# Moving adaLN modulation steps of a two-layer hybrid trunk into the attention loop (8 cores of Trainium2)

## The chip, the cores and the metric

The kernel runs on the 8 cores of one Trainium2 chip. Every core does the same program on its own share of the batch, with no exchange between cores: two context sequences of 256 tokens and one sample sequence of 1024 tokens, 1536 tokens in all. The metric is the device time of the slowest core in microseconds (us).

## What is computed

Two layers run over the tokens. In each layer a conditioning vector first makes six modulation vectors (adaLN): `m = silu(cond) @ w_ada[l] + b_ada[l]`, 1024 by 6144, split into shift, scale and gate for the mixer (sh1, sc1, g1) and for the FFN (sh2, sc2, g2). Context tokens use one constant condition, sample tokens their own, so on a core the product has two rows.

```python
h = rms_norm(x, norm1_g[l]) * (1 + sc1) + sh1
p_pool, p_q, p_k, p_v, p_uv = split(h @ w_in[l])
y = concat([pool branch, differential attention, spatial-gating branch]) @ w_out[l]
x = x + g1 * y
h2 = rms_norm(x, norm2_g[l]) * (1 + sc2) + sh2
gate, up = split(h2 @ w_ffn_in[l])
x = x + g2 * ((silu(gate) * up) @ w_ffn_out[l])
```

Differential attention is the difference of two softmaxes per head (4 heads); the sample tokens also see 256 cached keys and values. After layer 1 there is a final rms_norm.

## The kernel before, in words

The activations stay on chip as feature-major tiles X (float32) and HY (bfloat16), 8 blocks of 128 features by 3 tiles of 512 tokens. Tile 0 holds the context tokens. Weights come in pieces of 256 columns (512 KB as bfloat16) into RING, four slots used in turn; `load_piece` (L331) queues one DMA on POOL's queue, which waits until the slot's last reader is done. The order of the `load_piece` calls is the order of the transfers.

Everything is written by hand into one program list per engine (`Sched.add`, L65); line 159 is the helper that emits all of them, so in the trace nearly every row has L159, and rows are told apart by their tiles. Each engine runs its list in order. Waits are worked out from what each operation reads and writes. The PSUM banks 0 to 7 are resources: whoever writes a bank waits for its earlier readers.

`ada_steps(l)` (L426) is a generator with 24 steps. Step j loads piece j of `w_ada[l]`, runs 8 matmuls of the two condition columns (SCT) against the piece into bank 7, lets ACT copy the 2 x 256 result into MROW, runs two small PE transposes of MROW into the same bank, and lets DVE add the bias and write two columns of MOD (L438). The next step's first matmul writes bank 7 and so waits for that DVE add. Steps 4 to 7 give sc1 and steps 0 to 3 sh1, which the first norm needs; g1 is in steps 8 to 11, sh2 and sc2 in 12 to 19, g2 in 20 to 23.

The order of the work around the change, for layer l:

- Before layer 0, eight steps of `ada_steps(0)` run; the remaining 16 are handed to `layer(0)` as `ada_cur` (L1015). Layer 1 gets an empty iterator.
- First norm and first products (L587 to 591): pool, q and half of k, one token tile at a time.
- From `tokmajor_k(0)` (L606) to the attention: token-major k, the pooling sums on DVE (L633 to 640), the other half of k, v with the score bounds (`bstep`), the gelu and gating branch. `ada_more(4)` stands in it four times (L607, L643, L648, L716), the 16 remaining steps in layer 0 and nothing in layer 1.
- Attention (L808 to 888): 12 units, one after the other. Four short ones (context, one per head) have 2 key chunks, eight long ones (sample, head by half) have 10. In a unit, chunk kc has `scores(kc)`, two score products into banks 0 and 1 for even kc and 2 and 3 for odd kc, then one exp on ACT, then `pv(kc)`, four matmuls into banks 4 to 7. `scores` runs one chunk ahead. `stage1` (L820) ends a unit on DVE: in long units four copies out of banks 4 to 7, two reciprocals, two products and a combination; in short ones it reads the banks directly. `stage2` (L838) normalises the unit before: it runs in the next unit after chunk 5 (long) or 1 (short), with an ACT square, a PE matmul into bank 3, ACT Ln and Exp, and a DVE product into HY.
- After `stage2` of the last unit, `ada_more(24)` (L891) drains whatever `ada_cur` still holds (nothing before), then w_out (L903 to 906).
- FFN: norm 2 with the first two column pairs (L925 to 939), then nine column pairs jp = 2 to 10 (L941 to 956). Ahead of each pair, `ada_next` (L942) runs three steps of `ada_steps(1)` for jp below 8 and two after, all 24 in layer 0 and none in layer 1. Then the FFN output.

Of the kernel before, what the change touches and what calls it, by code (L numbers as in the profile page):

```python
# [8 lines left out]
AF = mybir.ActivationFunctionType  # L9
# [15 lines left out]
PIECE = 256  # L25
# [132 lines left out]
def I(name, *a, **kw):  # L158
    return lambda e: getattr(e, name)(*a, **kw)  # L159
# [10 lines left out]
def build_program(taps=None, stop=None):  # L170
    nc = bass.Bass("TRN2", target_bir_lowering=False)
    S = Sched(nc)

    def CK(name):
        if stop == name:
            raise _Stop()
# [45 lines left out]
    IDF = sb("IDF", [128, 128], F32)  # L222
# [9 lines left out]
    SCT = sb("SCT", [128, 8, 2], BF16)  # L232
    MOD = sb("MOD", [128, 2, 48, 2], F32)
# [18 lines left out]
    MROW = sb("MROW", [2, 256], F32)  # L252
# [30 lines left out]
    PS = nc.alloc_psum_tensor("PS", [128, 8, 512], F32)  # L283
# [3 lines left out]
    bankR = [Res(f"bank{i}", excl=True) for i in range(8)]  # L287
    ringR = [Res(f"ring{i}") for i in range(RING_SLOTS)]
    ringD = [S.dsem(f"dring{i}") for i in range(RING_SLOTS)]
    constR = Res("consts")  # L290
# [12 lines left out]
    mrowR = Res("mrow")  # L303
    modR = [Res("mod0"), Res("mod1")]
    svR = Res("sv")
    miscR = Res("misc")
# [70 lines left out]
    for a in range(2):  # L377
        S.add("pe", I("transpose", PS[:, 6, a * 128:(a + 1) * 128], SV[:, a * 128:(a + 1) * 128], IDF[:]),
              reads=[constR], writes=[bankR[6]])
    S.add("dve", I("tensor_copy", out=SVT[:], in_=PS[:, 6, 0:256]), reads=[bankR[6]], writes=[svR])  # L380
    S.add("act", I("activation", out=SCT[:].rearrange("p k c -> p c k"),
                                        in_=SVT[:, 0:16].rearrange("p (c k) -> p c k", c=2), func=AF.Silu),
          reads=[svR], writes=[miscR])
    lv = TMPF[:, 0, :].rearrange("p (l b two n) -> p l b two n", l=2, b=2, two=2)
    S.add("dve", I("tensor_tensor", out=TMPF[:, 1, 0:256].rearrange("p (l b n) -> p l b n", l=2, b=2),
                                           in0=lv[:, :, :, 0, :], in1=lv[:, :, :, 1, :], op=ALU.mult),
          reads=[constR], writes=[tmpR[1]])
# [3 lines left out]
    for l in range(2):  # L391
# [3 lines left out]
              reads=[miscR], writes=[miscR])  # L395
        S.add("dve", I("tensor_scalar", out=GSUB[:, l:l + 1], in0=SVT[:, 60 + l:61 + l],
                                                    scalar1=1.0 - lam_init(l), scalar2=None, op0=ALU.mult),
              reads=[svR], writes=[miscR])

    for c in range(12):  # L400
        b = c % 2
        S.add("sp", I("dma_start", out=STG[:, b, :], in_=xin[c * 128:(c + 1) * 128, :]),
              writes=[stgR[b]], dsem=stgD[b])
        for half in range(2):
            bk = 2 * b + half
            for kk in range(4):
                k = half * 4 + kk
                S.add("pe", I("transpose", PS[:, bk, kk * 128:(kk + 1) * 128],
                                                                          STG[:, b, k * 128:(k + 1) * 128], IDF[:]),
                      reads=[stgR[b], constR], writes=[bankR[bk]])  # L410
# [4 lines left out]
            if eng == "dve":  # L415
                S.add("dve", I("tensor_copy", out=dst, in_=src), reads=[bankR[bk]],
                      writes=[xR[half * 4 + i][t] for i in range(4)])
            else:
                S.add("act", I("activation", out=dst, in_=src, func=AF.Copy), reads=[bankR[bk]],
                      writes=[xR[half * 4 + i][t] for i in range(4)])  # L420

    def ada(l):
        for _ in ada_steps(l):
            pass

    def ada_steps(l):  # L426
        for j in range(24):
            slot, sres = load_piece(wrows(w_ada[l], j * PIECE))
            for k in range(8):
                S.add("pe", I("matmul", PS[0:2, 7, 0:PIECE], SCT[:, k, :], slot[:, k, :], start=(k == 0), stop=(k == 7)),  # L430
                      reads=[sres, miscR], writes=[bankR[7]])
            S.add("act", I("activation", out=MROW[:, 0:PIECE], in_=PS[0:2, 7, 0:PIECE], func=AF.Copy),
                  reads=[bankR[7]], writes=[mrowR])
            for i in range(2):
                S.add("pe", I("transpose", PS[:, 7, 256 + 2 * i:258 + 2 * i], MROW[:, i * 128:(i + 1) * 128], IDF[0:2, 0:2]),
                      reads=[mrowR, constR], writes=[bankR[7]])
            a0 = 2 * j
            S.add("dve", I("tensor_tensor", out=MOD[:, l, a0:a0 + 2, :], in0=PS[:, 7, 256:260].rearrange("p (a c) -> p a c", c=2),  # L438
                           in1=SVT[:, 128 + 48 * l + a0:130 + 48 * l + a0].unsqueeze(2).to_broadcast([128, 2, 2]), op=ALU.add),
                  reads=[bankR[7], svR], writes=[modR[l]])  # L440
            for (AA, goff, moff, jdone) in ((A1, 16, 8, 7), (A2, 32, 32, 19)):
                if j == jdone:
                    S.add("dve", I("scalar_tensor_tensor", out=AA[:, l, :, :], in0=MOD[:, l, moff:moff + 8, :], scalar=1.0,
                                   in1=SVT[:, goff + 8 * l:goff + 8 * l + 8].unsqueeze(2).to_broadcast([128, 8, 2]),
                                   op0=ALU.add, op1=ALU.mult), reads=[modR[l], svR], writes=[modR[l]])
            if j < 23:
                yield j
# [73 lines left out]
    def layer(l, ada_cur=iter(())):  # L521
        def ada_more(n):
            for _ in range(n):
                next(ada_cur, None)

        S.fence([r for hh in qR for r in hh] + [r for hh in kR for r in hh] + kcR + vR + [r for uu in uR for r in uu]
                + ppR + [paR, pbR])
        S.add("dve", I("memset", PP[:, :, :], 0.0), writes=ppR)

        for cc in range(2):  # L530
            S.add("sp", I("dma_start", out=STG[:, cc, 0:512], in_=ck[l, cc * 128:(cc + 1) * 128, :]),
                  writes=[stgR[cc]], dsem=stgD[cc])
            S.add("pool", I("dma_start", out=VT[:, cc, :], in_=cv[l, cc * 128:(cc + 1) * 128, :]),
                  writes=[vR[cc]], dsem=cvD[cc])
        for cc in range(2):
            for h in range(4):
                S.add("pe", I("transpose", PS[:, 6 + cc, h * 128:(h + 1) * 128],
                                                              STG[:, cc, h * 128:(h + 1) * 128], IDF[:]),
                      reads=[stgR[cc], constR], writes=[bankR[6 + cc]])
# [64 lines left out]
                      reads=[stgR[b]], writes=[outR], dsem=outD[b])  # L604

        tokmajor_k(0, k0slot, k0res)  # L606
        ada_more(4)  # L607

        Wd = PADW

# [29 lines left out]
        pool_finish(1, PA, PB, paR, pbR)  # L640

        CK(f"pool{l}")
        ada_more(4)  # L643
        slot, sres = load_piece(wrows(W, 768 + 256))
        for hh in range(2):
            fm_group(slot, sres, hh * 128, 8, hy_rhs, hy_res, ev_qk(KT, kR, 2 + hh, kcol))
        tokmajor_k(1, slot, sres)
        ada_more(4)  # L648
        CK(f"qk{l}")
        grp = (  # L650
            dict(qa=0, qn=512, ka=1280, kn=512, qres=lambda h: [qR[h][0]], kres=lambda h: [kR[h][0]]),
# [42 lines left out]
        for hp in range(2):  # L694
            slot, sres = load_piece(wrows(W, 1280 + hp * 256))
            for c in range(12):
# [11 lines left out]
                if c < 4:  # L708
                    b = c % 2
# [3 lines left out]
                                                                     in_=STG[:, b, 0:256]),  # L713
                          reads=[stgR[b]], writes=[outR], dsem=outD[b])

        ada_more(4)  # L716
        CK(f"v{l}")
        bstep()
        slot, sres = load_piece(wrows(W, 1792))
# [130 lines left out]
        for U in units:  # L850
            h, nkc, u = U["h"], U["nkc"], U["u"]

            def scores(kc):
                sbk = (kc % 2) * 2
                for (o0, w, qcol, kcol, vch) in U["halves"]:
                    kcs = slice(kcol + kc * 128, kcol + (kc + 1) * 128)
                    qcs = slice(qcol, qcol + w)
                    S.add("pe", I("matmul", PS[:, sbk, o0:o0 + w], KT[0:64, h, kcs], QT[0:64, h, qcs], start=True, stop=True),
                          reads=U["kres"] + U["qres"], writes=[bankR[sbk]])
                    S.add("pe", I("matmul", PS[:, sbk + 1, o0:o0 + w], KT[64:128, h, kcs], QT[64:128, h, qcs], start=True, stop=True),  # L860
                          reads=U["kres"] + U["qres"], writes=[bankR[sbk + 1]])
                eb = (kc % 4) * 2
                S.add("act", I("activation", out=EB[:, eb:eb + 2, :], in_=PS[:, sbk:sbk + 2, :], func=AF.Exp, scale=0.125, bias=NBA[:, 2 * u:2 * u + 1]),
                      reads=[bankR[sbk], bankR[sbk + 1], nbaR[u]], writes=[ebR[eb], ebR[eb + 1]])

            def pv(kc):
                for br, (bo, bz) in enumerate(((B_O1, B_Z1), (B_O2, B_Z2))):
                    eb = (kc % 4) * 2 + br
                    for hi_, (o0, w, qcol, kcol, vch) in enumerate(U["halves"]):
                        vc = vch[kc]  # L870
                        S.add("pe", I("matmul", PS[:, bo, o0:o0 + w], VT[:, vc, h * 128:(h + 1) * 128], EB[:, eb, o0:o0 + w],
                                      start=(kc == 0 and hi_ == 0), stop=(kc == nkc - 1 and hi_ == len(U["halves"]) - 1)),
                              reads=[vR[vc], ebR[eb]], writes=[bankR[bo]])
                    S.add("pe", I("matmul", PS[:, bz, :], ONES[:], EB[:, eb, :], start=(kc == 0), stop=(kc == nkc - 1)),
                          reads=[miscR, ebR[eb]], writes=[bankR[bz]])

            flush_at = min(5, nkc - 1)
            scores(0)
            for kc in range(nkc):
                if kc + 1 < nkc:  # L880
                    scores(kc + 1)
                pv(kc)
                if kc == flush_at and pending is not None:
                    stage2(pending)
                    pending = None
            stage1(U)
            pending = U
# [18 lines left out]
                fm_group(slot, sres, mm * 128, 8, hy_rhs, hy_res, resid_evac(2)(pc * 2 + mm))  # L906

        CK(f"wout{l}")
        ada_it = ada_steps(l + 1) if l + 1 < 2 else iter(())

        def ada_next(n):
            for _ in range(n):
                next(ada_it, None)
# [25 lines left out]
                    ffn_evac(j, t, bg, bu)  # L939
        CK(f"norm2{l}")  # L940
        for jp in range(2, 11):  # L941
            ada_next(3 if jp < 8 else 2)  # L942
            gslot, gres = load_piece(wrows(w_fi[l], jp * 256))
            uslot, ures = load_piece(wrows(w_fi[l], DFF + jp * 256))
            for jj in range(2):
                j = jp * 2 + jj
                for k in range(8):
                    for t in range(NT):
                        S.add("pe", I("matmul", PS[:, t, :], gslot[:, k, jj * 128:(jj + 1) * 128], HY[:, k, tile(t)], start=(k == 0), stop=(k == 7)),
                              reads=[gres, hyR[k][t]], writes=[bankR[t]])  # L950
                for k in range(8):
                    for t in range(NT):
                        S.add("pe", I("matmul", PS[:, 3 + t, :], uslot[:, k, jj * 128:(jj + 1) * 128], HY[:, k, tile(t)], start=(k == 0), stop=(k == 7)),
                              reads=[ures, hyR[k][t]], writes=[bankR[3 + t]])
                for t in range(NT):
                    ffn_evac(j, t, t, 3 + t)

        CK(f"ffnin{l}")
        for _ in ada_it:
            pass  # L960
        for pc in range(4):
# [191 lines left out]
```

How the kernel before makes its waits and increments, by code:

```python
    def emit(self, eng, e):  # L135
        cnt = 0
        for op in self.ops[eng]:
            for d in op.waits:
                if d.dsem is not None:
                    e.wait_ge(d.dsem.sem, d.dcount)
                else:
                    e.wait_ge(self.sems[d.eng], d.sigcount)
            ins = op.fn(e)
            if op.dsem is not None:
                ins.then_inc(op.dsem.sem, 16)
            elif op.sig:
                ins.then_inc(self.sems[eng], 1)
# [906 lines left out]
        @block.sync  # L1054
        def _(e):
            S.emit("sp", e)
            for d in final_waits:
                e.wait_ge(d.sem, d.count)
```

## Time and profile before

| what | us |
|---|---|
| median of the runs shown | 2257.87 |
| lowest of the runs shown | 2255.98 |
| the profiled execution, its own time | 2252.8 |
| its span (first to last instruction of the slowest core) | 2251.2 |
| TensorE busy in it | 1599.2 (71%) |
| VectorE (DVE) busy | 785.9 (35%) |
| ScalarE (ACT) busy | 622.9 (28%) |

All durations come from the one profiled execution of the slowest core, core 7. PE is TensorE, POOL is GpSimd, SP the queue engine of the other transfers. Times in rows are counted from the start of the span. A timeline row has start, duration, engine, line, operation, output and input tiles, shape and count, and in brackets the idle time before it and what ended it. A window row has, for a stretch, the busy time of each engine with its count of instructions, then the granted TensorE clock (1.00 is 2.4 GHz, 0.50 is 1.2 GHz), the share of DMA time and the rate.

### The profile page before, as it was taken

Reading aid. Unit: us, or ns where it says so; the run is one execution under the profiler, and the core shown is the slowest. Engines: PE = TensorE matmul, PEld = TensorE weight load, DVE = VectorE, ACT = ScalarE, POOL = GpSimd, SP = SyncE. Lnnn points to the kernel's source line nnn. Section 1 sums busy time; section 2 is a strip of 40 time slices with the busy share of each in tenths; the row PEclk is TensorE's granted clock in tenths of the full one; section 3 lists DMA queues with packets and bytes.
Section 4 is the critical chain, followed back from the end, with each engine's and each line's share of the span. In section 5 each row is a group of like instructions: output and inputs, shape, how many; then the busy total and the mean of one; then the engine's idle time right before and its main releaser. Section 6 shows DMA issues by size and latency. Waiting matters only on the chain.

```text
span 2251.2 us, 21008 instructions; the slowest of 8 cores (2235.4 to 2251.2 us)
## 1 busy us (share of the span) xinstructions
PE 1599.2 (71%) x7134; PEld 707.6 (31%) x7134; DVE 785.9 (35%) x1140; ACT 622.9 (28%) x900; POOL 143.6 (6%) x171
## 2 busy tenths in 40 slices
PE   3676364447768778889997656446777779999973
PEld 2322152222213223344443125222222324444432
DVE  1233532545654321111112475255555331111123
ACT  1242012236651421111002412235662331111013
POOL 2101001000000011111000000100000000000000
PEclk9687687659988778999998788757998879999986
DMA  8705351300002057656433030200000213333312
GB/s 164 108 1 73 48 94 25 42 0 0 1 0 33 5 66 94 80 76 87 53 43 43 0 47 29 38 10 1 0 0 10 28 24 52 47 47 37 51 28 100
DMA packets 158951, 94.99 MB, mean 42 GB/s; under 512 B 5760, under 2 KB 154880, under 8 KB 158848
## 3 DMA queue, kind: packets, MB, share of 16 engines
q0 software_dynamic: 148432, 74.82, 26.6%
q1 hardware_dynamic: 10416, 18.83, 2.6%
q8 instruction: 60, 0.98, 0.2%
q14 instruction: 43, 0.35, 0.1%
HBM read 157.96 MB, written 10.49 MB: 75 GB/s over the span
## 4 chain that ended last, share of the span: by engine, by line
PE 55%; DVE 21%; ACT 9%; issue 7%; DMA 5%; SPq 1%; DVEq 1%; POOL 0%; ACTq 0%; POOLq 0%
PE PS L159 55%; DVE TMPF L159 12%; DVE ARENA L159 4%; DVE NBS L159 3%; ACT SQ L159 2%; DMA STG<-xin 2%; ACT XB L159 2%; ACT TMPF L159 1%; ACT ARENA L159 1%; DVE POOLED L159 1%; DMA RING<-w_ada 1%; ACT L159 1%; DMA yout<-STG 1%; DVE ST L159 1%; DVE HY L159 1%
## 5 line engine op out<-in xcount | busy, mean ns | idle before, releaser
L159 PE MATMUL PS<-HY,RING 128*128 128x512 bf16 x3072 | 747.4, 404 | 109.1 <-ACT HY L159 77.5
L159 PEld LDWEIGHTS PS<-HY,RING 128*128 128x128 bf16 x3072 | 310.0, 102 | 534.7 <-issue 224.1
L159 PE MATMUL PS<-ARENA 64*128 64x512 bf16 (+3 forms) x768 | 226.3, 410 | 87.2 <-DVE TMPF L159 51.6
L159 DVE TENSOR_TENSOR ARENA<-PS,XB 128x512 bf16<-128x512 f32 x132 | 87.8, 688 | 434.6 <-PE PS L159 415.7
L159 PE MATMUL PS<-ARENA,RING 128*128 128x512 bf16 x1056 | 228.7, 379 | 2.2 <-DVE ARENA L159 1.3
L159 ACT ACTIVATE XB<-PS 128x512 bf16<-128x512 f32 x164 | 93.6, 596 | 480.9 <-PE PS L159 306.1
L159 ACT ACTIVATE ARENA<-PS,NBA 128x1024 bf16<-128x1024 f32 x176 | 193.1, 1112 | 89.5 <-PE PS L159 89.3
L159 DVE SCALAR_TENSOR_TENSOR X<-PS,MOD,X 128x512 f32<-128x512 f32 x96 | 66.2, 744 | 250.7 <-PE PS L159 250.7
L159 PE MATMUL PS<-ARENA,ONES 128*128 128x512 bf16 x352 | 152.9, 434 | 0.0
L159 PEld LDWEIGHTS PS<-ARENA,RING 128*128 128x128 bf16 x1056 | 103.2, 98 | 127.5 <-issue 3.6
L159 PEld LDWEIGHTS PS<-ARENA 64*128 64x128 bf16 (+1 forms) x768 | 59.4, 102 | 256.1 <-issue 239.1
L159 PE MATMUL PS<-RING,HY 128*128 128x256 bf16 x704 | 97.0, 303 | 55.6 <-DMA RING<-w_in 37.3
L159 PE MATMUL PS<-SQ,ONES 128*128 128x512 bf16 x144 | 65.1, 465 | 95.1 <-ACT SQ L159 90.5
L159 ACT ACTIVATE SQ<-X 128x512 bf16<-128x512 f32 x120 | 69.6, 623 | 203.2 <-PE PS L159 149.9
L159 PE MATMUL PS<-RING,SCT 128*2 128x256 bf16 x384 | 69.5, 342 | 53.8 <-DVE MOD L159 44.7
L159 DVE RECIPROCAL TMPF<-TMPF 128x512 f32<-128x512 f32 x32 | 107.0, 3343 | 0.0
L159 PEld LDWEIGHTS PS<-RING,HY 128*128 128x128 bf16 x704 | 75.0, 108 | 76.4 <-issue 61.0
L159 DVE TENSOR_TENSOR TMPF<-X,RSTD 128x512 f32<-128x512 f32 x96 | 61.8, 685 | 105.4 <-ACT RSTD L159 105.4
L335 POOL DMA_DIRECT2D RING<-w_ffn_in x44 | 38.5, 874 | 920.8 <-PE PS L159 920.5
L159 DVE TENSOR_REDUCE NBS<-PS 128x2 f32<-128x1024 f32 (+2 forms) x32 | 60.5, 1891 | 62.9 <-PE PS L159 62.8
L159 ACT ACTIVATE ARENA<-PS 128x512 bf16<-128x512 f32 (+1 forms) x44 | 25.4, 598 | 185.4 <-DVE X L159 116.7
L159 ACT ACT_TABLE_LOAD x30 | 38.5, 1283 | 134.1 <-PE PS L159 54.6
(91 smaller groups left out, 1035.8 us busy)
## 6 DMA issues: line engine op xcount, KB each, us to landing
RING<-w_ada POOLq DMA_DIRECT2D x48, 512.0 KB, 8.0
RING<-w_ffn_in POOLq DMA_DIRECT2D x44, 512.0 KB, 6.1
RING<-w_in POOLq DMA_DIRECT2D x18, 512.0 KB, 8.6
RING<-w_ffn_out POOLq DMA_DIRECT2D x16, 512.0 KB, 5.7
STG<-xin SPq DMA_DIRECT2D x12, 512.0 KB, 5.2
yout<-STG SPq DMA_DIRECT2D x12, 512.0 KB, 2.6
RING<-w_out POOLq DMA_DIRECT2D x8, 512.0 KB, 10.0
RING<-w_ffn_out POOLq DMA_DIRECT2D x8, 384.0 KB, 4.8
```

What stands on the lines that cost most here:

```text
L159: return lambda e: getattr(e, name)(*a, **kw)
L335: S.add("pool", lambda e, d=dst[:, 0:nk, 0:ncols], s=src_ap: e.dma_start(out=d, in_=s), writes=[ringR[i]], dsem=ringD[i])
```

## The change

The bank of the steps becomes a variable, 7 by default and 3 inside the attention loop. The four `ada_more(4)` calls ahead of the attention go. In the loop each unit runs three steps after `pv(1)`: `ada_att(3)` takes 12 steps from `ada_cur` (layer 0's 8 to 19) in the four short units, then the 24 steps of layer 1 in the eight long ones. Layer 0's last four steps come out of the `ada_more(24)` that already stood behind the attention. The calls in the FFN then find both iterators empty. In layer 1 nothing is left to issue at any of these places, before or after.

```diff
+    ada_bank = {"b": 7}
     def ada_steps(l):
...
-                S.add("pe", I("matmul", PS[0:2, 7, 0:PIECE], ...), reads=[sres, miscR], writes=[bankR[7]])
+                S.add("pe", I("matmul", PS[0:2, ada_bank["b"], 0:PIECE], ...), reads=[sres, miscR], writes=[bankR[ada_bank["b"]]])
...
+        ada_it = ada_steps(l + 1) if l + 1 < 2 else iter(())
+        att_taken = {"n": 0}
+
+        def ada_att(n):
+            for _ in range(n):
+                if att_taken["n"] < 12:
+                    att_taken["n"] += 1
+                    next(ada_cur, None)
+                else:
+                    next(ada_it, None)
...
         tokmajor_k(0, k0slot, k0res)
-        ada_more(4)
...
         CK(f"pool{l}")
-        ada_more(4)
...
         tokmajor_k(1, slot, sres)
-        ada_more(4)
...
-        ada_more(4)
         CK(f"v{l}")
...
                 pv(kc)
+                if kc == 1:
+                    ada_bank["b"] = 3
+                    ada_att(3)
+                    ada_bank["b"] = 7
                 if kc == flush_at and pending is not None:
...
-        ada_it = ada_steps(l + 1) if l + 1 < 2 else iter(())
...
         for jp in range(2, 11):
-            ada_next(3 if jp < 8 else 2)
+            if jp < 6:
+                ada_more(1)
+            ada_next(1)
...
         CK(f"ffnin{l}")
+        ada_more(24)
         for _ in ada_it:
             pass
```

## Rows read from the trace of the kernel before

**Rows 1.** The page, busy time of each engine over the span.

```profile
PE 1599.2 (71%) x7134; PEld 707.6 (31%) x7134; DVE 785.9 (35%) x1140; ACT 622.9 (28%) x900; POOL 143.6 (6%) x171
```

**Rows 2.** Windows: ahead of attention, attention, w_out to FFN output; layer 0, then 1.

```profile
201.44:468.29 266.85, 128.92 (x770) 80.73 (x771) 107.73 (x207) 51.92 (x97) 22.68 (x23) 0.70 0.39 54
1314.23:1510.89 196.66, 99.19 (x610) 64.33 (x611) 104.91 (x190) 46.31 (x81) 8.70 (x7) 0.74 0.16 27
468.29:683.70 215.41, 145.23 (x573) 43.65 (x573) 119.41 (x102) 123.11 (x134) 0.00 (x0) 0.83 0.00 1
1510.89:1722.56 211.67, 142.08 (x572) 43.34 (x573) 119.42 (x102) 122.50 (x132) 0.00 (x0) 0.85 0.00 1
683.70:1087.54 403.84, 343.13 (x1512) 149.52 (x1513) 85.43 (x152) 79.73 (x138) 42.81 (x50) 0.88 0.50 64
1722.56:2058.22 335.66, 296.32 (x1273) 125.57 (x1272) 80.53 (x125) 72.00 (x114) 21.79 (x25) 0.93 0.31 39
```

**Rows 3.** PE timeline ahead of the attention, layer 0 (the last row: layer 1).

```profile
212.02 0.34 PE L159 MATMUL PS<-IDF,MROW 2*128 2x2 f32 x2 [3.73 <-ACT MROW L159]
212.78 1.87 PE L159 MATMUL PS<-RING,SCT 128*2 128x256 bf16 x8 [0.41 <-DVE MOD L159]
...
216.14 1.86 PE L159 MATMUL PS<-RING,SCT 128*2 128x256 bf16 x8 [0.48 <-DVE MOD L159]
...
255.01 1.87 PE L159 MATMUL PS<-RING,SCT 128*2 128x256 bf16 x8 [29.27 <-DVE MOD L159]
...
1349.00 0.59 PE L159 MATMUL PS<-XB,PM 128*128 128x512 bf16 x1 [16.85 <-DVE TMPF L159]
```

**Rows 4.** PE timeline in the FFN of layer 0, and a window in it.

```profile
828.92 13.92 PE L159 MATMUL PS<-HY,RING 128*128 128x512 bf16 x50
...
885.32 1.03 PE L159 MATMUL PS<-RING,SCT 128*2 128x256 bf16 x8
...
887.70 1.03 PE L159 MATMUL PS<-RING,SCT 128*2 128x256 bf16 x8 [0.48 <-DVE MOD L159]
...
1012.88 10.96 PE L159 MATMUL PS<-HY,RING 128*128 128x512 bf16 x50
...
829.00:835.00 6.00, 6.00 (x15) 2.14 (x16) 0.16 (x1) 0.00 (x0) 0.78 (x1) 0.50 1.17 157
```

**Rows 5.** Timeline of a short unit of layer 0: PE, then DVE.

```profile
489.17 0.59 PE L159 MATMUL PS<-ARENA 128*128 128x256 bf16 x2 [5.73 <-DVE TMPF L159]
...
492.54 0.63 PE L159 MATMUL PS<-SQ,ONES 128*128 128x512 bf16 x1
...
484.77 3.36 DVE L159 RECIPROCAL TMPF<-PS 128x512 f32<-128x512 f32 x1
```

**Rows 6.** PE timeline of long units of layer 0 (the first row: the first long one).

```profile
520.93 0.38 PE L159 MATMUL PS<-SQ,ONES 128*128 128x512 bf16 x1 [0.84 <-ACT SQ L159]
...
549.83 0.38 PE L159 MATMUL PS<-ARENA 128*128 128x512 bf16 x1 [1.31 <-DVE TMPF L159]
...
552.18 0.83 PE L159 MATMUL PS<-ARENA 64*128 64x512 bf16 x3
...
560.05 0.38 PE L159 MATMUL PS<-SQ,ONES 128*128 128x512 bf16 x1 [2.33 <-ACT SQ L159]
```

**Rows 7.** DVE timeline of the same long unit: stage1 of the unit before, first and last.

```profile
547.73 2.48 DVE L159 COPY TMPF<-PS 128x512 f32<-128x512 f32 x4 [5.24 <-PE PS L159]
...
558.43 0.75 DVE L159 SCALAR_TENSOR_TENSOR TMPF<-TMPF,LAM 128x512 f32<-128x512 f32 x1
```

**Rows 8.** PE timeline at the end of the attention of layer 0.

```profile
682.18 0.59 PE L159 MATMUL PS<-SQ,ONES 128*128 128x512 bf16 x1 [12.06 <-ACT SQ L159]
683.70 16.60 PE L159 MATMUL PS<-HY,RING 128*128 128x512 bf16 x66 [0.93 <-ACT TMPF L159]
```

**Rows 9.** The page, DMA issues: size of one, median us to landing.

```profile
RING<-w_ada POOLq DMA_DIRECT2D x48, 512.0 KB, 8.0
...
RING<-w_out POOLq DMA_DIRECT2D x8, 512.0 KB, 10.0
```

More of the change, by code:

```diff
@@ L429, in ada_steps @@
             for k in range(8):
[L430 to L433, printed above, removed]
+                S.add("pe", I("matmul", PS[0:2, ada_bank["b"], 0:PIECE], SCT[:, k, :], slot[:, k, :], start=(k == 0), stop=(k == 7)),
+                      reads=[sres, miscR], writes=[bankR[ada_bank["b"]]])
+            S.add("act", I("activation", out=MROW[:, 0:PIECE], in_=PS[0:2, ada_bank["b"], 0:PIECE], func=AF.Copy),
+                  reads=[bankR[ada_bank["b"]]], writes=[mrowR])
             for i in range(2):
-                S.add("pe", I("transpose", PS[:, 7, 256 + 2 * i:258 + 2 * i], MROW[:, i * 128:(i + 1) * 128], IDF[0:2, 0:2]),
-                      reads=[mrowR, constR], writes=[bankR[7]])
+                S.add("pe", I("transpose", PS[:, ada_bank["b"], 256 + 2 * i:258 + 2 * i], MROW[:, i * 128:(i + 1) * 128], IDF[0:2, 0:2]),
+                      reads=[mrowR, constR], writes=[bankR[ada_bank["b"]]])
             a0 = 2 * j
-            S.add("dve", I("tensor_tensor", out=MOD[:, l, a0:a0 + 2, :], in0=PS[:, 7, 256:260].rearrange("p (a c) -> p a c", c=2),
+            S.add("dve", I("tensor_tensor", out=MOD[:, l, a0:a0 + 2, :], in0=PS[:, ada_bank["b"], 256:260].rearrange("p (a c) -> p a c", c=2),
                            in1=SVT[:, 128 + 48 * l + a0:130 + 48 * l + a0].unsqueeze(2).to_broadcast([128, 2, 2]), op=ALU.add),
-                  reads=[bankR[7], svR], writes=[modR[l]])
+                  reads=[bankR[ada_bank["b"]], svR], writes=[modR[l]])
             for (AA, goff, moff, jdone) in ((A1, 16, 8, 7), (A2, 32, 32, 19)):
```

## The prediction, made before the changed kernel was run

> **What bounds the kernel now.** I read the page first: TensorE (PE) is busy 71% of the span and nothing else comes near [rows 1]. So every change is read on PE's list, which runs in order. The second view is the table of windows by stage [rows 2]. Layer 1 does the same work as layer 0 in each stage but runs no modulation step in any, so the trace holds its own comparison. Ahead of the attention layer 0 takes 266.85 us and layer 1 196.66; from w_out to the FFN output 403.84 against 335.66; in the attention, where neither has a step, 215.41 against 211.67. The third view is the timeline, for one step's chain. At the low clock a step starts at 212.78 and the next at 216.14, a period of 3.36 [rows 3], of which PE works 1.87 + 0.34; the rest it stands: the copy on ACT, then the add on DVE that frees the bank. At the high clock the period is 887.70 - 885.32 = 2.38 [rows 4]. A step is thus a chain through three engines that holds PE's list throughout, wherever it stands.
>
> **Part 1, what leaves.** Sixteen steps leave the stretch ahead of the attention. Where their DVE add queues behind the pooling sums, PE waits 29.27 for it [rows 3]. With them gone the stretch should be layer 1's: 266.85 - 196.66 = 70.2 saved. What is late next is there too: PE's own wait of 16.85 on DVE (same group), inside layer 1's 196.66. Twenty-four steps leave the FFN: 403.84 - 335.66 = 68.2. At the low clock alone they would cost 24 x 3.36 = 81, at the high one 24 x 2.38 = 57; 68.2 lies between, and includes the slow restart of the products behind them (50 matmuls in 13.92 against 10.96 behind high-clock steps [rows 4]). Both numbers come from whole stages, so waits, transfers and clock are in them. Together 138.4. On the queues, the w_in pieces no longer stand behind the w_ada pieces, as in layer 1.
>
> **Part 2, short units: 12 steps in four.** The bank is not spare: odd chunks' scores and stage2 use bank 3, so whoever writes it next waits for the third add. A short unit is a serial chain: PE's first product into banks 4 to 7 waits 5.73 for stage1 of the unit before on DVE, and stage2's matmul follows at 492.54, right after `pv(1)` [rows 5]. The steps go in just there. DVE is free then (its stage1 began at 484.77, same group), but the next stage1 is queued behind the three adds, so nothing of it runs beside them. Cost at the low clock, at which these units run (0.59 and 0.63 for a matmul, against 0.38 in long units [rows 6]): 3 x 3.36 = 10.1 a unit, 40.6 for four with 0.2 for the first. Ends: 3 x 2.38 = 7.1 a unit, and with a transfer late in each, case D.
>
> **Part 3, long units: 24 steps in eight.** The first has a short unit before it, so DVE is free early: three steps at the high clock, 7.3, and a slow restart of 2.5, 9.8. In the other seven the add of the first step meets stage1 of the unit before. On DVE that begins at 547.73 and ends at 558.43 + 0.75 = 559.18 [rows 7]. `pv(1)` ends, and the chunk after it begins, at 552.18 [rows 6]. The first step's matmuls (1.03), copy and transposes are over by 554.2, and its add comes at 559.2. PE stands five us; a gap of 3.73 was enough for the next matmuls to fall from 1.03 to 1.87 [rows 3], so I take the second and third step low: the second starts at about 559.5, the third 3.36 later, and with 2.88 up to its transposes the scores go on at 565.75. That is 13.6 later than 552.18, plus 0.1 for the bank. What comes back: PE's wait for stage2's square, 2.33 now [rows 6], is there because stage1 ends late; with the steps between, stage1 is long done and the wait is that of the first long unit, 0.84 (same group), 1.5 less. The restart at the low clock that follows the 2.33 now moves behind the steps. It costs some 2 us now; behind low-clock steps the trace has a window of six us of dense matmuls wholly at 0.50 [rows 4], three lost. I add 0.8. So 13.7 - 1.5 + 0.8 = 13.0 a unit, 91 for seven. Ends: all at the high clock, with no slower restart than now, 13.7 - 1.8 - 1.5 - 0.8 = 9.6; staying low, case C. ACT's copies (36 in all) stand behind an exp that is over when they are asked for: nothing.
>
> **Part 4, the last four steps.** They come behind stage2's matmul, after PE's wait of 12.06 [rows 8], not inside it: four periods less the last add, 3 x 3.36 + 2.88 = 13.0, less the 0.9 that PE waits there now, 12.1. Ends 9 and 20: the w_out pieces, loaded long before now, wait for ring slots that these steps free. The first is asked for about 2 us into them and lands some 8 to 10 later [rows 9], just in time; 8 is the price if it is not.
>
> **The sum.** Added: 40.6 + 9.8 + 91 + 12.1 = 153.5. Removed: 138.4. Net +15.1 on the profiled 2252.8, 2267.9. The lowest and the median of the runs shown lie 3.2 and 5.1 above the profiled execution; I give 2270, half a per cent above the median.
>
> The queue of transfers: three pieces a unit, each 512 KB, 8.0 to landing [rows 9], asked for when the slot's reader is done. A piece is needed four steps later, a short unit of about 21 us or a long one of about 33: covered.
>
> **Rivals.**
>
> B, faster: the steps vanish into idle PE time. In the attention PE stands 215.41 - 145.23 = 70.2 us [rows 2]. Were all of it filled, 83.3 of the 153.5 would be left: 2252.8 - 138.4 + 83.3 = 2198, with the same 2 us, 2200. For it: the idle time is real, and the pre-attention stretch shows that a step is mostly waiting. Against: the gaps lie at other places, in front of `pv(0)` (1.31 and 5.73 [rows 5, 6]), at stage2's square and at the very end (12.06), and the steps stand in none of them. The Trainium skill speaks for this rival: Perfetto Trace Analysis, Optimization Strategy, says that where the busiest engine changes between regimes, interleaving them may gain. By that rule the change would go as B; the trace agrees that the regimes differ, but the lists here interleave one step's waits with nothing.
>
> C, slower: the clock. Chunks 2 to 5 of a long unit take 560.05 - 2.33 - 552.18 = 5.54 [rows 6], 1.39 a chunk at the high clock. If the steps leave PE low until the next unit, eight chunks cost 11.1 more, 8.6 beyond the 2.5 counted, in eight units 69: 2339. It decides from 4.3 us a unit more, where the change passes 2%. For it: six us of dense matmuls at 0.50 [rows 4], and 50 matmuls taking 3 us longer. Against: those 50 did recover within the same run of matmuls, and chunks 2 to 9 are as dense but for 0.84. The Trainium skill, TensorE: Matmul & The Clock Gate, HAM oscillation, warns of just this, idle gaps that send every burst of a loop back to a cold start; the trace agrees that gaps do it (212.78 after 212.02), and by that rule alone the time would be C's.
>
> D, a little slower: transfers late in the short units, where three pieces in a row at 8.0 need 24 us against 21; 3 to 8 us in each of four units, 2282 to 2302.
>
> **Chances.** The exchange of like for like (2270) 0.66, D 0.08, B 0.14, C 0.12. The likeliest's own range is 2245 to 2290. Toward B, all steps at the high clock give 4 x 7.1 + 7.3 + 7 x 9.6 + 9 = 112, or 2228; I set the low end at 2230. Toward C, half its price gives 2305, the high end. A measurement here can tell about 2% from no change, 45 us: faster by more is B, 0.14; within it the forecast and D, 0.74; slower is C, 0.12.
>
> **What would show it.** The stretch ahead of attention in layer 0 at about 197 us and w_out to FFN output at about 336 plus up to 2; the attention of layer 0 with the four steps at about 215 + 153 = 369 (the steps' part right if long units are about 33 apart and PE shows a wait near 5 on DVE MOD in seven of them); stage2's wait near 0.8. I am wrong if the long units grow by under 9 or over 17 us, if the removed stages don't fall to layer 1's lengths, or if PE waits on w_ada in the attention.

## The result and the profile after

The changed kernel took 2276.22 us (median of nine runs); the ratio to the kernel before is 1.0085, 95% interval 1.0066 to 1.0103. That is 0.85% slower, some 19 us, within the 2% that count as no change here. The forecast was 2270, half a per cent above the median of before. The profiled execution took 2272.93 us, 20 more than that of before. Some executions of these kernels run some per cent longer, at a lower granted clock on the cores of one die or both; all ratios compare executions without that.

Two lines of the page of after: the busy times, and the DMA issue of the w_ada pieces.

```profile
PE 1600.2 (70%) x7134; PEld 705.5 (31%) x7134; DVE 785.2 (35%) x1140; ACT 622.5 (27%) x900; POOL 143.6 (6%) x171
...
RING<-w_ada POOLq DMA_DIRECT2D x48, 512.0 KB, 6.3
```

The busy times are those of [rows 1] to a few us: the same instructions run, at other places. Only idle time can have moved, so the stages come next. The slowest core is now core 5, before it was core 7; so that one core is compared with itself, these are core 7's windows of after, for the three stages of layer 0 (ahead of the attention, attention with the last four steps, w_out to the FFN output).

```profile
201.00:406.54 205.54, 97.54 (x611) 63.79 (x612) 104.83 (x190) 46.40 (x81) 8.70 (x7) 0.74 0.17 29
406.54:770.01 363.47, 231.02 (x972) 85.35 (x973) 126.25 (x145) 137.34 (x174) 34.47 (x40) 0.73 0.44 56
770.01:1106.45 336.44, 296.36 (x1273) 125.31 (x1273) 80.71 (x126) 70.70 (x113) 22.32 (x27) 0.92 0.33 42
```

Against [rows 2] the first stage lost 61.3 us, the attention gained 148.1, and the third lost 67.4: +19.4 in all, against the 18.6 by which this core's span grew (2251.2 to 2269.8): the whole difference is in these three stages. Two of the three are near the forecast (363.5 where 369 stood, 336.4 where 336 stood); the first came to 205.5 where 196.7 stood.

The timeline of PE after (core 5): steps in short units, a long unit, and the end of the attention.

```profile
428.42 1.03 PE L159 MATMUL PS<-RING,SCT 128*2 128x256 bf16 x8
...
446.65 1.86 PE L159 MATMUL PS<-RING,SCT 128*2 128x256 bf16 x8
...
482.71 0.58 PE L159 MATMUL PS<-ARENA 128*128 128x512 bf16 x1 [5.25 <-DVE TMPF L159]
...
511.11 0.38 PE L159 MATMUL PS<-ARENA 128*128 128x512 bf16 x1 [1.31 <-DVE TMPF L159]
...
513.46 1.03 PE L159 MATMUL PS<-RING,SCT 128*2 128x256 bf16 x8
...
520.68 1.86 PE L159 MATMUL PS<-RING,SCT 128*2 128x256 bf16 x8 [5.32 <-DVE MOD L159]
...
524.05 1.87 PE L159 MATMUL PS<-RING,SCT 128*2 128x256 bf16 x8 [0.49 <-DVE MOD L159]
...
526.86 1.67 PE L159 MATMUL PS<-ARENA 64*128 64x512 bf16 x3
...
535.23 0.38 PE L159 MATMUL PS<-SQ,ONES 128*128 128x512 bf16 x1 [0.91 <-ACT SQ L159]
...
712.91 0.38 PE L159 MATMUL PS<-ARENA 128*128 128x512 bf16 x1 [1.31 <-DVE TMPF L159]
...
756.82 0.59 PE L159 MATMUL PS<-SQ,ONES 128*128 128x512 bf16 x1 [12.06 <-ACT SQ L159]
...
770.09 1.46 PE L159 MATMUL PS<-HY,RING 128*128 128x512 bf16 x3
```

The reader is to see the bracket at 520.68: PE stands 5.32 us for the DVE add of the step before, the second step starts at the low clock (1.86 in place of 1.03), and so does the third. The next chunk's products (`scores`) go on at 526.86, 13.4 after the first step's start. A unit begins with `pv(0)`, the row that ends PE's wait of 1.31 for DVE's TMPF: from 511.11 to 712.91 there are six long units of (712.91 - 511.11) / 6 = 33.63.

Why the add is late shows in DVE's timeline of the same unit.

```profile
519.72 0.75 DVE L159 SCALAR_TENSOR_TENSOR TMPF<-TMPF,LAM 128x512 f32<-128x512 f32 x1
520.38 0.15 DVE L159 TENSOR_TENSOR MOD<-PS,SVT 128x4 f32<-128x4 f32 x1
```

The first add runs directly behind the last operation of stage1 of the unit before, with no idle time ahead of it: DVE had been at work all along, and the add was queued.

Two rows of PE's timeline of before give the base for the unit: `pv(0)` of the second and of the eighth long unit.

```profile
529.54 0.38 PE L159 MATMUL PS<-ARENA 128*128 128x512 bf16 x1 [1.31 <-DVE TMPF L159]
...
651.76 0.38 PE L159 MATMUL PS<-ARENA 128*128 128x512 bf16 x1 [1.31 <-DVE TMPF L159]
```

Six units in 122.22, or 20.37 each. A long unit grew by 33.63 - 20.37 = 13.3 us.

### The profile page after: what moved, and what is told of

Read it like the earlier page. It is cut to its first block, busy times and chain, and to the rows that moved or that the text cites. A ratio compares the mean times of both kernels' runs of the same rounds, so it can differ in the third digit from the quotient of the medians.

```text
span 2271.4 us, 21021 instructions; the slowest of 8 cores (2260.4 to 2271.4 us)
## 1 busy us (share of the span) xinstructions
PE 1600.2 (70%) x7134; PEld 705.5 (31%) x7134; DVE 785.2 (35%) x1140; ACT 622.5 (27%) x900; POOL 143.6 (6%) x171
## 4 chain that ended last, share of the span: by engine, by line
PE 56%; DVE 21%; ACT 10%; issue 8%; DMA 3%; DVEq 1%; SPq 1%; ACTq 0%; POOL 0%; POOLq 0%
PE PS L159 56%; DVE TMPF L159 12%; DVE ARENA L159 4%; DVE NBS L159 3%; ACT SQ L159 2%; DMA STG<-xin 2%; ACT XB L159 2%; ACT TMPF L159 1%; DVE POOLED L159 1%; ACT ARENA L159 1%; ACT L159 1%; DMA yout<-STG 1%; DMA RING<-w_in 1%; ACT MROW L159 1%; DVE ST L159 1%
## 5 line engine op out<-in xcount | busy, mean ns | idle before, releaser
L159 PE MATMUL PS<-HY,RING 128*128 128x512 bf16 x3072 | 729.3, 397 | 114.6 <-ACT HY L159 77.6
L159 PE MATMUL PS<-ARENA 64*128 64x512 bf16 (+3 forms) x768 | 240.6, 429 | 85.9 <-DVE TMPF L159 53.1
L159 PE MATMUL PS<-ARENA,ONES 128*128 128x512 bf16 x352 | 158.0, 449 | 0.0
L159 PEld LDWEIGHTS PS<-ARENA 64*128 64x128 bf16 (+1 forms) x768 | 61.3, 103 | 263.0 <-issue 247.7
L159 PE MATMUL PS<-RING,SCT 128*2 128x256 bf16 x384 | 75.3, 362 | 50.0 <-DVE MOD L159 49.9
```

## The experiments

The theory after this reading: a step in a long unit costs twice over. Its chain (PE, ACT, PE, DVE) holds PE's list, and its first add waits behind stage1. The rivals are a clock that stays low, transfers, and steps that would be free at a better place. Four kernels first change places or leave the steps out; four more change the chain.

### Long units' steps behind chunk 5

```diff
-                if kc == 1:
+                if kc == flush_at:
```

`flush_at` is 5 in long units and 1 in short ones, so only the long units change.

> The changed kernel with the three steps of a long unit moved from behind chunk 1 to behind chunk 5, just ahead of stage2; short units as they are. Theory (each step holds PE for its whole chain, and in long units the first add also queues behind stage1 of the unit before on DVE): stage1 is over when the first add is asked for, so PE's wait of about 5.3 us on DVE MOD goes in seven units, the first two steps run at the high clock, and the steps cover stage2's wait for its square. A long unit is then 7 to 10 us longer than in the kernel before instead of 13.4: 25 to 45 us less than the changed kernel, 2231 to 2252. Rival (the place does not matter, the price is three chains and a slow restart wherever they stand): at most 10 us less, 2266 or more.

Measured: 2223.41 us, ratio to before 0.9857 (0.9842 to 0.9872); before on the same chip 2257.18. That is 53 us below the changed kernel, and lower than any of the expectations. PE's timeline (core 5):

```profile
508.61 0.38 PE L159 MATMUL PS<-ARENA 128*128 128x512 bf16 x1 [1.31 <-DVE TMPF L159]
...
516.42 1.03 PE L159 MATMUL PS<-RING,SCT 128*2 128x256 bf16 x8
...
518.74 1.03 PE L159 MATMUL PS<-RING,SCT 128*2 128x256 bf16 x8 [0.42 <-DVE MOD L159]
...
521.18 1.86 PE L159 MATMUL PS<-RING,SCT 128*2 128x256 bf16 x8 [0.48 <-DVE MOD L159]
...
524.54 0.58 PE L159 MATMUL PS<-SQ,ONES 128*128 128x512 bf16 x1 [0.48 <-DVE MOD L159]
...
668.38 0.38 PE L159 MATMUL PS<-ARENA 128*128 128x512 bf16 x1 [1.31 <-DVE TMPF L159]
```

The 5.32 is gone, and two of the three steps run at the high clock. PE's wait for stage2's square, 2.33 in [rows 6], is gone as well: the steps stand in its time, and what is left in the bracket at 524.54 is the last add. Six units take (668.38 - 508.61) / 6 = 26.63, so a unit grows by 6.3 where it grew by 13.3. One line of place made a change that was slower by 0.85% one that is faster by 1.4%; both are within the 2%, both intervals clear of 1. The place matters, so the rival (the same price wherever the steps stand, 2266 or more) is out.

### Each half of the change alone

Only layer 0's 16 steps moved (the 24 of layer 1 back in the FFN):

```diff
-                else:
-                    next(ada_it, None)
...
-            if jp < 6:
-                ada_more(1)
-            ada_next(1)
+            ada_next(3 if jp < 8 else 2)
```

> Half of the change: layer 0's 16 steps moved as in the changed kernel (12 into the short units, 4 behind the attention), layer 1's 24 steps left in the FFN. Theory: the stretch ahead of the attention gives back 61 to 70 us; the short units cost 7.4 to 10 each, 30 to 40, and the four steps 12: 2235 to 2250, faster than the kernel before by about 1%. Rival (what the attention takes does not depend on where DVE is busy): the loss is shared by all steps alike, 17 us over 40 steps, so 16 steps lose 7: 2266.

Only layer 1's 24 steps moved (layer 0's back ahead of the attention, `ada_more(4)` at its four places):

```diff
+        ada_more(4)
...
-                if att_taken["n"] < 12:
+                if att_taken["n"] < 0:
...
-                if kc == 1:
+                if kc == 1 and nkc > 2:
```

> The other half: layer 1's 24 steps into the eight long units behind chunk 1, layer 0's 16 steps left where the kernel before has them. Theory: the FFN gives back 67 to 68 us, the first long unit costs 9.6 and seven cost 13.4 each, 103: 2290 to 2300, slower than the kernel before by 1.5%. The two halves' differences add up to that of the whole change, about 17 us. Rival (loss shared alike): 24 of 40 steps, 10 us, 2269. Rival (the steps use PE's idle time in the attention): faster than before, under 2259.

Measured: layer 0's half took 2245.4 to 2249.9, ratio 0.9961 (0.9947 to 0.9975), so about 9 us faster, at the upper edge of what was expected. Layer 1's half took 2292.2 and 2292.5, some 35 us slower, inside what was expected (two runs, so no interval). So the two halves have opposite signs: leaving the stretch ahead of the attention for the short units pays, leaving the FFN for chunk 1 of the long units doesn't. They add to +26, not to the +19 of the whole. Part of that is layer 0's half alone: its FFN, which still has the steps, took 416.43 on its slowest core (core 2) and 403.84 on core 7 of before. Late transfers are most of these 12.6 us: in that stage PE waits 7.3 in all for w_ada pieces and 8.9 for w_ffn_in there, 4.4 and 0.5 on core 7 of before. Why its cores differ was not tried.

### The 40 steps left out

```diff
     def ada_steps(l):
         for j in range(24):
+            if l == 1 or j >= 8:
+                continue
```

> The changed kernel without the 40 steps that the change moves: layer 0's steps 8 to 23 and all of layer 1's are left out with their transfers, and MOD, A1 and A2 are set to constants. It measures the removed term by itself. Theory: 138 us less than the kernel before, 2121 (2112 to 2130), with layer 0's stretch ahead of the attention at 197 and its w_out to FFN output at 336. Rival: that stretch stays near the 205 of the changed kernel because its wait is on DVE's pooling sums and on stores, not on the steps: 8 us more.

Measured: 2131.29 us, ratio 0.9446 (0.9432 to 0.9460), 126 us below before, where my removed term was 138 and the expectation 2112 to 2130; the rival in the expectation, with the stretch ahead of the attention staying near 205, was right on this core. The window of that stretch (core 7):

```profile
200.66:405.86 205.20, 96.99 (x611) 63.58 (x612) 104.86 (x190) 46.40 (x81) 8.70 (x7) 0.73 0.18 29
```

It is as long as in the changed kernel, with no step anywhere behind it, so the missing 9 us are not the steps' doing: on this core layer 0 without steps is longer there than layer 1. It is not on every core: in this execution the stretch took 204.1 to 205.2 on cores 0, 2, 4, 6 and 7, and 198.4 on cores 1, 3 and 5 (more on this under Part 1). And the price of the steps at their new places is the whole distance from here to the changed kernel: 126 + 19 = 145.

### The direct form: the chain taken away

A step in another form: the weight piece stands in PE as 16 blocks of 128 x 128, and the two condition columns are the moving side. The result comes out feature-major, with no copy on ACT and no transposes, and one DVE add serves all steps of a call.

```diff
+            for i in range(2):
+                for k in range(8):
+                    S.add("pe", I("matmul", PS[:, bk, c0 + 2 * i:c0 + 2 * i + 2], slot[:, k, i * 128:(i + 1) * 128], SCT[:, k, :], start=(k == 0), stop=(k == 7)),
...
+            S.add("dve", I("tensor_tensor", out=MOD[:, l, a0:a0 + 2 * n, :], in0=PS[:, bk, c0:c0 + 4 * n]...
```

First at the places of before:

> The kernel before, places unchanged, with another form of the step: the weight piece is the stationary operand (16 blocks of 128 x 128) and the two condition columns move, so the result stands feature-major in PSUM at once: 16 matmuls of 2 columns, no copy on ACT, no transposes, and one DVE add for all steps of one call. Theory (a step costs PE its waits on ACT and DVE, not its arithmetic): without the waits a step is 16 weight loads, 1 to 1.7 us, in place of 2.4 to 3.4; 24 in the FFN cost 24 to 41 instead of 67, 16 ahead of the attention at most 27 instead of 61 to 70: 2165 to 2200. Rival (the steps are paid in arithmetic and clock): 16 loads of 128 columns cost as much as 8 of 2: 2240 or more.

Measured: four runs from 2215.5 to 2224.0, ratio 0.9832 (0.9805 to 0.9859), before 2257.77. Faster, but well short of what I expected. PE's timeline in its FFN (core 3):

```profile
787.05 0.56 PE L159 MATMUL PS<-SCT,RING 128*128 128x2 bf16 x16 [2.47 <-DMA RING<-w_ada]
791.21 0.57 PE L159 MATMUL PS<-SCT,RING 128*128 128x2 bf16 x16 [3.59 <-DMA RING<-w_ada]
...
827.48 3.15 PE L159 MATMUL PS<-HY,RING 128*128 128x512 bf16 x7 [5.39 <-DMA RING<-w_ffn_in]
```

A step is 0.56 us of PE in place of a period of 2.4 to 3.4 [rows 3, 4]. Now it waits for its own piece, and the products behind it for theirs: on this core PE waits 37.0 us in all for w_ada ahead of the attention of layer 0, and in its FFN 13.0 for w_ada and 27.3 for w_ffn_in. On core 7 of before these were 0, 4.4 and 0.5. The chain had hidden most of the transfers; without it they are the bound at these places.

Then at the places of the changed kernel (layer 1's steps behind chunk 1 of the long units):

> The changed kernel with the step in the direct form of e5_direct_before (16 matmuls of 2 columns, no copy, no transposes, one DVE add for the three steps of a unit), behind chunk 1 as in the changed kernel. The chain inside a step is gone, but the one add still queues behind stage1 on DVE in seven long units, and the next odd chunk's scores wait for it in bank 3. Theory: 3 to 5 us of matmuls and then a wait of 2 to 4 for DVE, less 1.5 at stage2: long units 5 to 7 longer than in the kernel before (13.4 in the changed kernel), short ones 3 to 5, the four steps at the end 4 to 7: 2185 to 2215. Rival (the wait on DVE is no part of the price once the chain is gone): long units 2 to 3 longer, under 2175.

Measured: 2189.4 and 2195.6, ratio 0.9714 (0.9685 to 0.9743), as expected in the sum, though not in its terms: the matmuls of a unit took 1.34 where 3 to 5 stood, the wait 5.67 where 2 to 4 stood. PE's timeline (core 4):

```profile
481.09 0.38 PE L159 MATMUL PS<-ARENA 128*128 128x512 bf16 x1 [1.31 <-DVE TMPF L159]
...
483.33 1.34 PE L159 MATMUL PS<-SCT,RING 128*128 128x2 bf16 x48
...
490.66 1.12 PE L159 MATMUL PS<-ARENA 64*128 64x512 bf16 x2 [5.67 <-DVE MOD L159]
...
498.49 0.38 PE L159 MATMUL PS<-SQ,ONES 128*128 128x512 bf16 x1 [0.79 <-ACT SQ L159]
...
642.18 0.38 PE L159 MATMUL PS<-ARENA 128*128 128x512 bf16 x1 [1.31 <-DVE TMPF L159]
...
687.52 12.64 PE L159 MATMUL PS<-HY,RING 128*128 128x512 bf16 x47 [5.24 <-DMA RING<-w_out]
```

Here the wait behind stage1 stands alone: three steps are 1.34 us, and then PE waits 5.67 for the one add, because the scores need the bank. Six units take (642.18 - 481.09) / 6 = 26.85, 6.5 more than before. Of these 1.3 are the steps and 5.7 the wait, and stage2's wait gives back 1.5 (0.79 where 2.33 stood). What is left, some 1 us by this estimate, is the low clock behind the gap, less the slow restart that the kernel before has behind stage2. The last row is a wait that the changed kernel doesn't have: with the four last steps over in 1.9 us, w_out comes late.

Then with layer 0's steps ahead of the attention and layer 1's in the long units behind chunk 5:

```diff
-                if kc == 1:
+                if kc == flush_at and nkc > 2:
```

> The direct form of e5_direct_before with layer 0's 16 steps where the kernel before has them and layer 1's 24 in the eight long units behind chunk 5, where stage1 is over and PE stands 2.33 us for stage2's square in the kernel before. Theory: three steps, 3 to 5 us, cover that wait and the one add meets an idle DVE, so a long unit grows by 1 to 3 us, 8 to 24 in all against 24 to 41 in the FFN: 5 to 25 us less than e5_direct_before, 2150 to 2185. Rival (steps are cheapest among dense matmuls at the high clock): not less than e5_direct_before.

Measured: 2156.1, 2161.4 and 2179.6, ratio 0.9595 (0.9526 to 0.9664), within what was expected. Against the direct form at the places of before that is by the ratios some 54 us less, where 5 to 25 were expected: the FFN steps had been paid in waits for transfers, which I had not counted. PE's timeline (core 4):

```profile
499.49 0.38 PE L159 MATMUL PS<-ARENA 128*128 128x512 bf16 x1 [1.31 <-DVE TMPF L159]
...
507.20 1.34 PE L159 MATMUL PS<-SCT,RING 128*128 128x2 bf16 x48
509.82 0.38 PE L159 MATMUL PS<-SQ,ONES 128*128 128x512 bf16 x1 [1.27 <-ACT SQ L159]
...
621.65 0.38 PE L159 MATMUL PS<-ARENA 128*128 128x512 bf16 x1 [1.31 <-DVE TMPF L159]
```

Six units in 122.16, 20.36 each: the steps cost nothing, where 1 to 3 us a unit were expected. They stand in PE's wait for the square, whose remainder is the 1.27.

The four combinations, growth of a long unit over 20.37:

| | behind chunk 1 | behind chunk 5 |
|---|---|---|
| chain of three steps | 13.3 (the changed kernel) | 6.3 |
| direct form, one add | 6.5 | 0.0 |

6.3 for the chain and 6.5 for the place make 12.8, against 13.3 with both. So about half of what three steps cost in a long unit is the chain, and half is the place, that is, the wait of the add behind stage1 with what follows from it. The direct form changes several things at once (its matmuls, no copy, no transposes, one add in place of three); these were not taken apart.

### All 40 steps in the attention, direct, behind chunk 5

```diff
-                if kc == 1:
+                if kc == flush_at:
...
-                if att_taken["n"] < 12:
+                if att_taken["n"] < 16:
...
-                    ada_att(3)
+                    ada_att(4 if U["copies"] and U["h"] < 2 else 3)
```

> All 40 steps in the attention in the direct form (16 matmuls of 2 columns, one DVE add a unit): three in each short unit behind chunk 1, four in each of the first four long units and three in the others behind chunk 5, where PE stands for stage2's square; nothing behind the attention. Layer 0's 16 steps come first. From e7_direct_chunk5: a long unit with three direct steps there is as long as in the kernel before, because 1.34 us of matmuls and the one add lie inside the 2.33 us. From e6_direct_after: a short unit grows by 1.6, up to 6 where a piece is late. Theory: the time without the steps, 2131, plus 4 x 1.6 to 4 x 6 and next to nothing for the long units: 2138 to 2158, the fastest of all. Rival (transfers of 512 KB, three or four in 20 us, become the bound once the chains are gone): 2170 or more.

Measured: 2137.68 us (three runs, 2134.1 to 2137.7), ratio 0.9447 (0.9417 to 0.9477): 5.5% faster than before, and just at or under the low end of what was expected; the rival of late transfers (2170 or more) is out. By its ratio it is as far below before as the kernel without the steps (0.9446). PE's timeline (core 3):

```profile
417.99 0.54 PE L159 MATMUL PS<-SCT,RING 128*128 128x2 bf16 x16 [1.08 <-DMA RING<-w_ada]
420.64 0.57 PE L159 MATMUL PS<-SCT,RING 128*128 128x2 bf16 x16 [2.12 <-DMA RING<-w_ada]
...
463.21 1.74 PE L159 MATMUL PS<-SCT,RING 128*128 128x2 bf16 x64
465.38 0.38 PE L159 MATMUL PS<-SQ,ONES 128*128 128x512 bf16 x1 [0.43 <-DVE MOD L159]
...
475.41 0.38 PE L159 MATMUL PS<-ARENA 128*128 128x512 bf16 x1 [1.31 <-DVE TMPF L159]
...
598.12 0.38 PE L159 MATMUL PS<-ARENA 128*128 128x512 bf16 x1 [1.31 <-DVE TMPF L159]
```

Long units are at 122.71 / 6 = 20.45, also with four steps in some of them. What is left on this core is mostly in the short units: from the attention's start (401.22) to `pv(0)` of the first long unit (454.17) are 52.95, where the kernel before took 42.5. In one of the four, two pieces are late by 1.08 and 2.12; in the others none is. The first long unit takes 2.5 more. So the steps are not free, and that the ratio equals the one without them is in part chance: the eight steps ahead of layer 0 stand in both kernels, but here in the direct form, and layer 0's stretch ahead of the attention begins 3.5 us earlier in the mean of the cores (196.4 against 199.8). This is the fastest of the kernels here that run all steps. The direct form at the places of before gave 0.9832, so in this form the move itself is worth some 3.9%.

## Why the prediction was right, and where its terms were off

**The sign and the size.** The forecast was an exchange of like for like, +15.1 net; the exchange is real, at +19. Both sides were too large: removed 126 to 129 where 138.4 stood, added 145 to 148 where 153.5 stood. That the total came within 6 us is in part luck, since these two errors offset each other.

**Part 1, what leaves, is where a term failed.** For the FFN 68.2 was predicted and 67.4 came. For the stretch ahead of the attention the step was "With them gone the stretch should be layer 1's", 70.2; it measured 61.3. On the core that the prediction read, layer 1 was not a copy of layer 0 without steps. Both layers in the trace of after (core 5) show where they part. PE's timeline, layer 0 and then layer 1:

```profile
235.73 0.59 PE L159 MATMUL PS<-XB,PM 128*128 128x512 bf16 x1 [18.82 <-DVE TMPF L159]
...
250.54 4.38 PE L159 MATMUL PS<-RING,HY 128*128 128x256 bf16 x24 [2.90 <-ACT STG L159]
...
1365.44 0.59 PE L159 MATMUL PS<-XB,PM 128*128 128x512 bf16 x1 [17.13 <-DVE TMPF L159]
...
1377.44 2.78 PE L159 MATMUL PS<-RING,HY 128*128 128x256 bf16 x24 [0.73 <-ACT STG L159]
```

Counted from the stretch's start (201.13 and 1330.66 on core 5), the first row is at 34.6 in layer 0 and 34.8 in layer 1: level. The second is at 49.4 against 46.8, the end of the stretch at 205.2 against 196.9. Between the two stand token-major k's products; they begin 2.8 later in layer 0, behind a wait for DVE, but end within 0.5 of layer 1's. What parts the layers begins with the stores of token-major k. ACT's timeline of layer 0, then of layer 1:

```profile
247.23 0.38 ACT L159 ACTIVATE STG<-PS 128x256 f32<-128x256 f32 x1 [2.01 <-DMA nk<-STG]
250.01 0.38 ACT L159 ACTIVATE STG<-PS 128x256 f32<-128x256 f32 x1 [2.40 <-DMA nk<-STG]
...
1375.20 0.38 ACT L159 ACTIVATE STG<-PS 128x256 f32<-128x256 f32 x1 [1.38 <-PE PS L159]
```

In layer 0 the copy waits for the store that still reads its STG buffer; in layer 1 this copy waits only for PE. PE stands 2.90 for it in place of 0.73, so the second row is 2.6 late, and the same 24 matmuls take 4.38 in place of 2.78, another 1.6. Of the remaining 8.3 - 2.6 - 1.6 = some 4 us, 1.3 are the next w_in piece (8.9 from its issue to the products that wait for it, 7.6 in layer 1); the rest is spread over the rows behind it, and none of it was tried.

The other cores of the same execution show that this is not the layer alone. Core 4 of after: its window of the stretch in layer 0, then PE and ACT at the place above.

```profile
200.51:398.96 198.45, 94.38 (x606) 63.06 (x611) 104.88 (x190) 46.39 (x81) 8.71 (x7) 0.74 0.17 30
...
247.84 2.78 PE L159 MATMUL PS<-RING,HY 128*128 128x256 bf16 x24 [0.78 <-ACT STG L159]
...
245.97 0.38 ACT L159 ACTIVATE STG<-PS 128x256 f32<-128x256 f32 x1 [1.38 <-PE PS L159]
```

Here the third copy waits for no store, the 24 matmuls run in 2.78, and the stretch is 198.4, within 2 us of layer 1 (197.1 on this core). In this execution cores 2, 4 and 6 took 198.4 to 198.8, core 0 201.9, and cores 1, 3, 5 and 7 204.5 to 205.5; the five slower ones are those on which the 24 matmuls took about 4.4 and not 2.78. (On cores 2 and 6 ACT did wait for the stores, 0.55 and some 2.1, and the matmuls still took 2.78.) The kernel before had two such groups too: 259.8 to 260.2 on cores 0, 3, 5 and 6, 266.5 to 270.4 on the others, and 196.6 to 197.4 in layer 1 on all. So the step fails because it compared a core of the long group with a layer that has no such group: on core 0 the same subtraction gives 260.2 - 196.7 = 63.5, near the 61.3 that core 7 gave back. Which cores are in the long group changes between executions (core 4 was in it before and is not after), but every execution looked at here has some, and the slowest core counts. The trace of core 7 of before had shown the store as well, one row in ACT's timeline of layer 0:

```profile
290.86 0.38 ACT L159 ACTIVATE STG<-PS 128x256 f32<-128x256 f32 x1 [3.63 <-DMA nk<-STG]
```

There the copy of a step stood behind this one on ACT's list, and PE's wait, at 291.64, bore the name of MROW. I had booked it as a cost of the step, and it stays without the steps (2.90 above). Why these stores hold their buffers longer on some cores, and in layer 0, was not tried.

**Part 2, short units.** Predicted 40.6; measured about 34: from the attention's start to `pv(0)` of the first long unit 42.5 before (468.29 to 510.78) and 76.4 after (406.30 to 482.71, core 5). With 9.6 for the first long unit, 7 x 13.3 = 93 for the others and 11.7 for the last steps that makes the attention's 148.1. The step that failed is "Cost at the low clock": in the rows of after the step at 428.42 runs in 1.03, the one at 446.65 in 1.86, and the rest are as mixed. So 34 / 4 = 8.5 a unit lies between the ends of 7.1 and 10.1, since the clock was high in some of the steps.

**Part 3, long units, held in size and in mechanism.** The wait of "five us" is 5.32; the second and third step run low; the scores go on 13.4 later where 13.6 stood; stage2's wait fell to 0.91 where 0.84 stood; the unit grew by 13.3 where 13.0 stood. The first long unit: from 482.71 to 511.11 it takes 28.4, before (`pv(0)` at 510.78 and 529.54) 18.8, so +9.6 where 9.8 stood. The table of four then shows by experiment what the prediction had only argued: the chain and the place each make about half of the price.

**Part 4, the last four steps.** From stage2's matmul at 756.82 to w_out at 770.09 are 13.27; before they were 1.52 [rows 8]; +11.75 where 12.1 stood. They stand behind PE's 12.06 and not in it, as argued, and w_out doesn't wait.

**The rivals.** B, steps hidden in idle PE time: not at chunk 1, but it named something real. Behind chunk 5 the steps stand in one of PE's gaps, stage2's square, and in the direct form they vanish in it (0.0). My "Against" held for this place and this form only. The Trainium skill's rule on interleaving regimes (Perfetto Trace Analysis, Optimization Strategy) thus agrees with the runs once the interleaved work hardly waits in PE's list: in the direct form the move took the ratio from 0.9832 to 0.9447, in the form with the chain to 1.0085. C, a clock that stays low until the unit's end: wrong. In the unit above the matmuls behind the steps are back at the high clock by the square at 535.23 (0.38), and in the direct form behind chunk 1, with an idle gap of 5.67, some 1 of the 6.5 us is left for the clock. The Trainium skill's warning about idle gaps in a loop (TensorE: Matmul & The Clock Gate, HAM oscillation) agrees in kind (1.03 before the gap of 5.32, 1.86 behind it), but the units here do not stay cold. What the clock costs is, by this estimate, that 1 us and another 2 x (3.36 - 2.38) = 2 for the two slow steps of the chain [rows 3, 4], where case C had 8.6 more. D, late transfers: not in the changed kernel, whose PE waits for no w_ada piece in the attention on any core, and pieces land in 6.3 in place of 8.0 [rows 9]. Transfers became the bound in the direct form at the places of before, which asks for pieces faster.

## What to carry to other kernels

Work placed in a loop "beside" other work cost nothing here only where it stood in a wait of the engine that bounds the loop and its own chain did not hold that engine's list. So find the gap in the timeline first, look at what is queued on every engine that the moved work goes through, and shorten its chain before moving it. When a layer without the work serves as a yardstick for one with it, compare the two on several cores, and row by row to the first place where they part: a wait that bears the name of the work that is to go can be a store's, in front of it on another engine's list.

## What the runs showed of the hardware that was not expected

- Sixteen matmuls with a new 128 x 128 weight block each and only two moving columns took 0.54 to 0.57 us, 34 to 36 ns each; 48 in a row took 1.34, 28 ns each. Eight matmuls with two stationary columns and 256 moving ones took 1.03 at the high clock. For this product of two rows, making the weights stationary halved PE's time, and saved the copy and the transposes besides.
- The stores of token-major k, 128 KB each, kept their buffers for unequal times in one program: in its second half ACT waited 2.01 and 2.40 for them in layer 0 on core 5, 0.96 for one of them on core 4, and not at all in layer 1 on core 5. In the first half it waited 1.0 to 1.4 in both layers on core 5. The cause is open.
- The same stretch of one program, with its own data on each core but the same work, took 198.4 to 198.8 us on three cores and 204.5 to 205.5 on four in the same execution.
